# A two-layer attention and mixture-of-experts kernel: scores of both row halves alternated, and a router with its weights stationary in two column halves

### What is the reference?

```python
# attention A: 8 heads of width 64
s = jnp.einsum('bcqhd,bckhd->bhcqk', qc, kb).astype(jnp.float32) * (HEAD_DIM ** -0.5)
...
# attention C: 4 heads x 2 maps of width 64, blocks of 128 queries
s = jnp.einsum('bqhcd,bkhcd->bhcqk', qblk, k).astype(jnp.float32)
...
def route(x_flat, router_w, router_bias):      # x_flat (256, 1024), router_w (1024, 64)
    scores = jax.nn.sigmoid((x_flat @ router_w).astype(jnp.float32))
    choice = scores + router_bias.astype(jnp.float32)
    ...
    _, idx = lax.top_k(jnp.where(emask, choice, -jnp.inf), TOP_K)
    w = jnp.take_along_axis(scores, idx, axis=-1)
    w = w / jnp.sum(w, axis=-1, keepdims=True) * ROUTED_SCALE
```

### What does the change do?

1. Scores: the task j = 0 now issues the matmuls of both tasks, alternating between the rows 0 to 63 and 64 to 127, after waiting for both banks. The task j = 1 issues nothing on TensorE.
2. Router: the weights (128 rows by 64 experts) are stationary and the 256 tokens move. Even k accumulate in the PSUM partitions 0 to 63, odd k in 64 to 127. ScalarE copies the result to SBUF, and a new task "fold" multiplies each 128 tokens of it (stationary) with two stacked 64x64 identities, which adds both halves and puts the tokens on partitions. The exponential and the routing wait for the fold.
3. One constant of 64 columns is added.

```diff
-    return tasks + [("xt", 1, g) for g in range(4)] + [("router", 0, 0), ("shared", 0, 0), ("rank", 0, 0),
+    return tasks + [("xt", 1, g) for g in range(4)] + [("router", 0, 0), ("fold", 0, 0), ("shared", 0, 0), ("rank", 0, 0),
                                                        ("shared", 1, 0)]
...
+        logits_t = sh_silu[:, 0, :]
...
                     elif kind == "router":
                         wait_task(act, l, task)
+                        free(nc.scalar.copy(logits_t, b[:, 0:S]), l, task)
+                    elif kind == "fold":
+                        wait_task(act, l, task)
                         free(nc.scalar.activation(score[:], b[:, 0:TT * NE].rearrange("p (t e) -> p t e", t=TT),
                                                   ACT.Exp, scale=-1.0), l, task)
...
-                wait_evac(dve, l, ("router", 0, 0))
+                wait_evac(dve, l, ("fold", 0, 0))
...
+                    if kind == "scores" and j == 1:
+
+                        continue
                     acquire(l, task)
...
-                        rows = slice(CHUNK * j, CHUNK * j + CHUNK)
+                        acquire(l, ("scores", i, 1))
                         for m in range(2):
-                            ins = mm(b[:, W * m:W * m + W], q_t[branch][rows, 2 * g + m, P * qt:P * qt + P],
-                                     k_t[branch][rows, 2 * g + m, 0:W], start=True, stop=True)
+                            for h in range(2):
+                                rows = slice(CHUNK * h, CHUNK * h + CHUNK)
+                                ins = mm(bank(l, ("scores", i, h))[:, W * m:W * m + W],
+                                         q_t[branch][rows, 2 * g + m, P * qt:P * qt + P],
+                                         k_t[branch][rows, 2 * g + m, 0:W], start=True, stop=True)
+                                if (m, h) == (1, 0):
+                                    ins.then_inc(bank_ready, 1)
...
                     elif kind == "router":
                         for g in range(4):
                             wait_evac(pe, l, ("xt", 1, g))
+                        for k in range(KD):
+                            half = NE * (k % 2)
+                            ins = mm(b[half:half + NE, 0:S], router_sb[:, k, :], x_t[:, k, :], start=(k < 2),
+                                     stop=(k >= KD - 2))
+                    elif kind == "fold":
+                        wait_evac(pe, l, ("router", 0, 0))
                         for t in range(TT):
-                            for k in range(KD):
-                                ins = mm(b[:, NE * t:NE * t + NE], x_t[:, k, P * t:P * t + P], router_sb[:, k, :],
-                                         start=(k == 0), stop=(k == KD - 1))
+                            ins = mm(b[:, NE * t:NE * t + NE], logits_t[:, P * t:P * t + P], const("fold"), start=True,
+                                     stop=True)
...
+    put("fold", (p[:, None] % NE == np.arange(NE)[None, :]).astype(np.float32))
```

More of the change, by code:

```diff
@@ L61 @@
 for _name, _width in (("ident", P), ("cos", S), ("sin", S), ("rotate", P), ("mask", S), ("iota", SLOTS),
-                      ("earlier", GROUPS * GROUPS), ("ones", P), ("ramp", 4 * 16), ("before", P)):
+                      ("earlier", GROUPS * GROUPS), ("ones", P), ("ramp", 4 * 16), ("fold", NE), ("before", P)):
     CONST[_name] = (CONST_COLS, CONST_COLS + _width)
@@ L1051, in _ @@
                         norm(l, 0)
-                    if task == ("router", 0, 0):
+                    if task == ("fold", 0, 0):
                         route(l)
```

### What does the profiler show before the change?

One profiled execution on the slowest core, in us unless ns is written; L12 is line 12 of the kernel. 1 busy time (PEld: TensorE's weight loads), 2 busy tenths in 40 slices (PEclk: granted clock), 3 DMA queues, 4 the chain that ended last, 5 costly groups with the idle time before them and its releaser, 6 DMA issues.

```text
span 1626.2 us, 21647 instructions
## 1 busy us (share of the span) xinstructions
PE 1540.6 (95%) x8770; PEld 960.6 (59%) x8770; DVE 517.1 (32%) x946; ACT 413.4 (25%) x653; POOL 332.8 (20%) x94
## 2 busy tenths in 40 slices
PE   4999899899999999999979989989999999999996
PEld 4989896744544544444478979946444444444442
DVE  2246563412222222222232575443222222222224
ACT  2446340211211211211236354311121121121121
POOL 3858581000000000000157575700000000000000
PEclk7999999899999999999989999989999999999998
DMA  8433347599999999879744243595999999996992
GB/s 255 173 129 131 126 176 319 221 398 426 424 411 412 418 409 410 358 315 410 317 146 156 104 156 123 189 372 214 423 427 412 419 417 406 415 415 249 416 416 83
DMA packets 79741, 495.86 MB, mean 305 GB/s; under 512 B 6080, under 2 KB 11456, under 8 KB 46656
## 3 DMA queue, kind: packets, MB, share of 16 engines
q1 hardware_dynamic: 72320, 487.31, 74.1%
q10 hardware_dynamic: 7360, 7.67, 1.5%
HBM read 493.92 MB, written 1.05 MB: 304 GB/s over the span
## 4 chain that ended last, share of the span: by engine, by line
PE 90%; DVE 6%; ACT 1%; ACTq 1%; DMA 0%; issue 0%; POOL 0%; SPq 0%; DVEq 0%
PE bank L1328 28%; PE bank L1171 17%; PE bank L1354 14%; PE bank L1283 8%; PE bank L1300 8%; PE bank L1241 4%; PE bank L1140 3%; PE bank L1258 2%; PE bank L1340 1%; PE bank L1315 1%; DVE arena L803 1%; PE bank L1249 1%; PE bank L1291 1%; ACT w_hi L573 1%; PE bank L1183 1%; DVE arena L804 1%
## 5 line engine op out<-in xcount | busy, mean ns | idle before, releaser
L504 POOL TENSOR_TENSOR w_lo<-ring_w,w_hi 128x2048 fp32r<-128x2048 f32 x64 | 298.7, 4674 | 709.1 <-ACT w_hi L573 696.2
L1171 PE MATMUL bank<-x_hi,w_hi 128*128 128x256 f32 x704 | 206.3, 293 | 21.7 <-DVE x_lo L929 12.2
L1171 PE MATMUL bank<-x_lo,w_hi 128*128 128x256 f32 x704 | 203.0, 288 | 0.0
L1171 PE MATMUL bank<-x_hi,w_lo 128*128 128x256 f32 x704 | 202.7, 288 | 0.0
L1328 PE MATMUL bank<-gu_a,arena 128*64 128x512 f32 x768 | 170.1, 595 | 0.0
L1328 PE MATMUL bank<-arena 128*64 128x512 f32 x768 | 170.1, 595 | 0.0
L1091 DVE TENSOR_TENSOR y_lo<-bank,y_hi 128x512 fp32r<-128x512 f32 x128 | 88.6, 692 | 227.5 <-ACT y_hi L698 227.5
L1079 DVE SCALAR_TENSOR_TENSOR hid<-hid,gate_s,bank 128x256 f32<-128x256 f32 x64 | 30.7, 480 | 404.9 <-ACT hid L689 404.9
L1171 PEld LDWEIGHTS bank<-x_hi,w_hi 128*128 128x128 f32 x704 | 139.0, 197 | 26.3 <-issue 22.8
L1171 PEld LDWEIGHTS bank<-x_lo,w_hi 128*128 128x128 f32 x704 | 139.0, 197 | 0.2
L1171 PEld LDWEIGHTS bank<-x_hi,w_lo 128*128 128x128 f32 x704 | 138.9, 197 | 0.0
(11 more groups left out here) (179 smaller groups left out, 2088.6 us busy)
## 6 DMA issues: line engine op xcount, KB each, us to landing
gu_a<-in_expert_w_gate_up SPq DMA_DIRECT2D x24, 4096.0 KB, 14.1
arena<-in_expert_w_gate_up SPq DMA_DIRECT2D x24, 4096.0 KB, 14.7
ring_w<-in_expert_w_gate_up SPq DMA_DIRECT2D x32, 2048.0 KB, 10.8
ring_w<-in_w_in SPq DMA_DIRECT2D x25, 2048.0 KB, 8.2
dn_a<-in_expert_w_down SPq DMA_DIRECT2D x24, 2048.0 KB, 12.3
arena<-in_expert_w_down SPq DMA_DIRECT2D x24, 2048.0 KB, 11.7
dn_c<-in_expert_w_down SPq DMA_DIRECT2D x16, 2048.0 KB, 11.9
ring_w<-in_w_out SPq DMA_DIRECT2D x4, 2048.0 KB, 8.4
```

The costliest lines, as they stand in the source:

```text
L504: pool.tensor_tensor(chunk_part(w_lo, n), chunk_in(n), chunk_part(w_hi, n).bitcast(F32), ALU.subtract).then_inc(w_lo_ready, 1)
L1171: ins = mm(b[:, S * c:S * c + S], lhs, rhs, start=(k == 0 and a + w == 0), stop=(k == KD - 1 and a == 1))
```

### How fast was the old version?

| what | before |
|---|---|
| median of 3 runs | 1628.69 us (1628.48 to 1630.86) |
| the profiled execution, its own time | 1627.95 us |
| its span in the trace | 1626.2 us |
| TensorE matmul busy (PE) | 1540.6 us, 95% |
| VectorE (DVE), ScalarE (ACT), GpSimd (POOL) busy | 517.1, 413.4, 332.8 us |
| chain that ended last, by engine | PE 90%, DVE 6%, ACT 1% |
| HBM traffic | 304 GB/s over the span |

### What was expected?

TensorE, busy for 95% of the span, was taken as the bound. Scores 2.5 us plus router 2 us made 4.5 us less, a little lost in later waits: 1624.6 us predicted, range 1621.0 to 1628.8 us.

### Faster or slower?

The kernel needs nearly the same time, 0.2% less.

The change makes the kernel a little faster: 1625.74 us (1623.05 to 1628.91, 20 runs) against 1628.42 us (1626.41 to 1630.86, 20 runs). The ratio is 0.998, with a 95% interval of 0.9974 to 0.9987, so 2.1 to 4.2 us.

What follows compares the result with a forecast made beforehand.

Steps and rivals of the forecast that it cites:

- Router, the term of 2 us: Router with copy and fold: 5.25 us against 6.78 us, 0.75 to 1.5 us kept per layer, counted as 2 us in both.
- Scores, the term of 2.5 us: Score units of both layers: alternated row halves run side by side, shedding 0.55 or 0.28 us a unit, counted as 2.5 us.
- That whatever TensorE sheds moves the end: Scores and router on TensorE's queue: time shed there moves the kernel's end unless another engine's wait stands behind it.
- The rival, a clock held low through the shared expert by the gap ahead of the fold: Shared-expert stage: idle gap before the fold keeps the clock at half, some 3 us a layer, 1631 us; slower given 0.09.

### Why was the prediction right in its direction and wrong on the scores?

**The main cause.** The gain comes from the router: a kernel with the new router alone measured 0.999 (0.9981 to 0.9999) and, on another chip, 0.9982 (0.9973 to 0.9991) of the time before, and one with the alternated scores alone 1.0004 (0.9995 to 1.0013). Holding the router's weights stationary in two column halves cut its matmuls from 7.06 to 3.68 us at the half clock. With copy and fold it is 5.12 us, against 6.85 us before, and the stage from the router's first matmul to the rank matmuls shrank by 1.1 and 0.75 us in the two layers. With all router matmuls in one column half they took 6.52 us, so the halves side by side are what shortens them. In one profiled execution the clock also came back to full within the new router, and the first layer's stage was 3.5 us shorter than before; the times of other executions suggest the same there.

**Router, the term of 2 us: right in size, and in its mechanism where the clock comes back late.** The forecast put the new router at 3.5 us, the wait for the copy and its handovers at 0.9 us and the fold at 0.85 us, 5.25 us in sum; the trace has 3.68, 0.56 and 0.88 us, 5.12 us in sum. It foresaw that half of what is shed at the half clock is given back by the shared expert, 0.75 to 1.5 us kept in each layer; measured were 1.1 and 0.75 us, and the shared expert's first part indeed grew from 8.4 to 9.1 us. It had no clock that comes back within the router. The Trainium skill, TensorEngine Tiling (Array Packing), section When to Use Tiling, advises just this swap of the stationary and the moving operand with column tiling where the moving side has 64 columns. The trace bears out the two parts together: with all eight matmuls in one column half the router took 6.52 us instead of 3.68 us.

**Scores, the term of 2.5 us: this step failed, it was nothing.** The prediction priced a wide unit of scores (256 keys) at 1.44 us and a narrow one (128 keys) at 0.72 us, took these as the cost of row halves that run one after the other, and expected 0.89 and 0.44 us by the price of expert matmuls in column halves. The row halves already ran side by side. With all scores forced into one row half, a wide unit took 1.92 us to the next task and a narrow one 1.08 us; in the kernel before they took 1.07 and 0.65 us, and alternated 1.06 and 0.64 us. The 1.44 us was the busy time of a unit whose second half waited 0.3 us for its bank; a unit without that wait stood in the same trace with 1.14 us, and a single half, alone, with 1.13 us. A whole unit that takes no longer than its half would have told. Only the order of the code spoke for a gain. The Trainium skill, TensorE: Matmul & The Clock Gate, Part 3, section The mechanism, says that matmuls start and end strictly in order. By that rule the old issue (two of one half, then two of the other) would leave only the middle two side by side: an estimate of three lengths of 0.43 us for a wide unit plus 0.2 us of change-over, 1.5 us. Both sizes come from the traces: two matmuls of one half took 1.06 us to the next task, four took 1.92 us. The measured 1.07 us does not fit it, and the measurement decides.

**That whatever TensorE sheds moves the end: not shown for the scores.** They shed nothing, so no run tested it. The first branch projection of each layer waits 7.4 us for VectorE, which must finish its pooling windows first. With all scores in one row half TensorE was 4.9 us late behind the first layer's last unit (1.5 us of it from a stretch of low clock), and the pooling windows began as late; but they took 15.5 us instead of 20.8 us, because fewer of their instructions ran beside GpSimd's weight splits, and the whole time was 1628.23 us. So between the scores and the end stands a chain on VectorE whose length depends on when it starts, and a microsecond off the scores need not be a microsecond off the kernel. The wait was to be seen in the trace before; the 95% busy share and the chain's 90% of TensorE hid it.

**The rival, a clock held low through the shared expert by the gap ahead of the fold: it did not come.** The gap was 0.55 us, the clock came back 9.3 and 9.4 us after the router's first matmul in the two layers (9.8 and 9.2 us before), and the stage became shorter in both. But with all router matmuls in one column half, busy for 6.5 us without a gap, it came back after 5.9 and 5.8 us. So the short router and its gap may still leave some low clock behind them; which of the two, the runs do not tell. The opposite danger was real in the old router: issued twice, it held the clock at 0.50 for all of its 13.9 us and cost its full price, 13.4 us in two layers.

**Why the sum still fell near: in part luck.** The forecast was 4.1 us less, the measured median is 2.7 us less. Of the 4.5 us that were counted, the 2.5 us of the scores were nothing, and part of the measured gain is an early return of the clock, which the forecast did not have. Of the 20 executions of the new kernel 13 have a mean of 1626.9 us, 1.8 us under the mean before (1628.7 us); that fits the 1.9 us of router time in the two profiles. The other 7 were all under 1624.2 us, which the kernel before never reached, and their mean is 1623.5 us, 3.4 us lower still; that fits an early clock, which took 2.4 us more off the first layer's stage in the one profile that has it (11.79 us instead of 14.17 us), and 0.8 us off the transposes ahead of it. Only one such execution was profiled, so this part is inferred. What stays open is whether the alternated scores add anything to it: by themselves they gave nothing, but side by side the whole change measured 0.997 (0.9959 to 0.998) and the router alone 0.9982 (0.9973 to 0.9991), which overlap.

### What carries over to other kernels?

Before pairing matmuls in array halves, look in the trace for a half that stands alone and one that has its partner behind it: if both take the same time, the pairing is already there. Where few columns move past large stationary tiles, try swapping the operands and using both column halves; here the weight loads' busy share (all of the stretch) was the sign, and the swap without the second half gave almost nothing. Price TensorE's time in a low-clock stretch by what the clock does afterwards, and look for the next wait on another engine, and for what sets its length, before counting any saving ahead of it.

### What did the runs show of the hardware that was not expected?

- Float32 matmuls of 64 rows, issued as two in the upper half and then two in the lower, ran as fast as alternated ones: 1.07 and 1.06 us for a wide unit, against 1.92 us when all lay in one half.
- A TensorE that is busy without a gap does not bring the clock back by that alone: with 64 moving columns per weight tile it was busy for 13.9 of 13.9 us and the clock stayed at 0.50; with both column halves filled and 256 moving columns it was at 1.00 by the end of the router in one execution, and stayed at 0.50 for the whole router in another; with 256 moving columns in one column half it came back 5.9 and 5.8 us after the router's start. The runs do not tell what decides.
- Four short VectorE instructions took 5.75 us beside a GpSimd instruction of 4.50 us, and 1.43 us where the next one began only at their end. A copy of 128x6 elements took 4.57 us beside a GpSimd instruction of 4.92 us, and 0.16 us without one.
